# A transformer kernel in which TensorE multiplies an identity by constants between its stages, and the same without those multiplications

**Profile.** One profiled execution on the slowest core, in us unless ns is written; L12 is line 12 of the kernel. 1 busy time (PEld: TensorE's weight loads), 2 busy tenths in 40 slices (PEclk: granted clock), 3 DMA queues, 4 the chain that ended last, 5 costly groups with the idle time before them and its releaser, 6 DMA issues. The chain is left out here.

```text
span 2615.3 us, 33452 instructions
## 1 busy us (share of the span) xinstructions
PE 2470.1 (94%) x12826; PEld 2027.7 (78%) x12826; DVE 1796.7 (69%) x1938; ACT 1386.7 (53%) x1433; POOL 20.2 (1%) x41
## 2 busy tenths in 40 slices
PE   7999998896999999999999999998899999889998
PEld 5589996565878787878787878687769988776997
DVE  4454555555888888888888888666646666754675
ACT  4333333423777777777777777434444454343443
POOL 0000000000000000000000000000000000000000
PEclk9599999777999999999999999998989998988999
DMA  7045553005989898989898989431214553122451
GB/s 304 9 165 189 182 194 129 17 16 227 356 328 362 324 364 327 363 330 360 326 360 328 362 331 363 158 146 64 89 73 162 190 180 117 65 73 78 166 191 50
DMA packets 77578, 550.29 MB, mean 210 GB/s; under 512 B 8833, under 2 KB 8945, under 8 KB 12065
## 3 DMA queue, kind: packets, MB, share of 16 engines
q1 hardware_dynamic: 73856, 536.90, 55.1%
q0 software_dynamic: 3616, 11.92, 1.3%
HBM read 547.74 MB, written 1.05 MB: 210 GB/s over the span
## 5 line engine op out<-in xcount | busy, mean ns | idle before, releaser
L491 DVE TENSOR_TENSOR w_lo<-raw,w_hi 128x2048 fp32r<-128x2048 f32 x508 | 1161.0, 2291 | 523.1 <-ACT w_hi L486 522.7
L486 ACT CAST w_hi<-raw 128x2048 fp32r<-128x2048 f32 x508 | 968.9, 1909 | 666.6 <-PE bank L659 652.5
L659 PE MATMUL bank<-w_hi,xT_hi 128*128 128x512 f32 x1184 | 479.3, 405 | 13.7 <-DVE xT_lo L1501 8.0
L659 PE MATMUL bank<-w_lo,xT_hi 128*128 128x512 f32 x1184 | 472.0, 399 | 0.0
L659 PE MATMUL bank<-w_hi,xT_lo 128*128 128x512 f32 x1184 | 471.4, 398 | 0.0
L659 PE MATMUL bank<-xT_hi,w_hi 128*128 128x256 f32 x1344 | 382.6, 285 | 16.5 <-DVE xT_lo L1504 14.2
L659 PE MATMUL bank<-xT_hi,w_lo 128*128 128x256 f32 x1344 | 381.8, 284 | 0.0
L659 PE MATMUL bank<-xT_lo,w_hi 128*128 128x256 f32 x1344 | 381.8, 284 | 0.0
L659 PE MATMUL bank<-w_hi,aT_hi 128*128 128x512 f32 x864 | 346.6, 401 | 6.8 <-DVE aT_lo L1568 5.3
L659 PE MATMUL bank<-w_lo,aT_hi 128*128 128x512 f32 x864 | 341.3, 395 | 0.0
L659 PE MATMUL bank<-w_hi,aT_lo 128*128 128x512 f32 x864 | 341.1, 395 | 0.0
(11 more groups left out here) (296 smaller groups left out, 2070.8 us busy)
## 6 DMA issues: line engine op xcount, KB each, us to landing
raw<-in_wu_eg SPq DMA_DIRECT2D x112, 1024.0 KB, 5.2
raw<-in_wu_eu SPq DMA_DIRECT2D x112, 1024.0 KB, 5.1
raw<-in_wu_ed SPq DMA_DIRECT2D x112, 1024.0 KB, 5.4
raw<-in_wu_up SPq DMA_DIRECT2D x44, 1024.0 KB, 4.8
raw<-in_wu_ffn_gu SPq DMA_DIRECT2D x28, 1024.0 KB, 4.8
raw<-in_wu_in SPq DMA_DIRECT2D x28, 1024.0 KB, 4.8
raw<-in_wu_down SPq DMA_DIRECT2D x22, 1024.0 KB, 4.8
raw<-in_wu_ffn_d SPq DMA_DIRECT2D x14, 1024.0 KB, 4.9
```

Of the source, the lines that this page charges most:

```text
L486: nc.scalar.copy(w_hi[:, place(i), :], src).then_inc(*E.hi.mark("unit", i))
L491: nc.vector.tensor_tensor(w_lo[:, place(i), :], raw[:, i % RAW, :], w_hi[:, place(i), :].bitcast(F32), ALU.subtract) \
L659: mm = nc.tensor.matmul(o, l[i], r[j], start=(first and n == 0), stop=(last and n == 2), skip_group_check=not lone)
```

**Old kernel.**

| | before |
|---|---|
| median of 3 runs | 2617.29 us |
| span of the profiled execution | 2615.3 us |
| PE busy | 2470.1 us (94%) |
| PEld busy | 2027.7 us (78%) |
| DVE busy | 1796.7 us (69%) |
| ACT busy | 1386.7 us (53%) |
| L654, the multiplications of the identity | x160, 71.9 us busy, 603 ns each |

**Reference program.**

```python
# layers 0, 1
x = layer_norm(alpha * x + a.reshape(B, S, N_HEADS * HEAD_DIM) @ w_o[i], ln_mix_g[i], ln_mix_b[i])
if i % 2 == 0:
    f = swiglu(x, w_ffn_gate[j], w_ffn_up[j], w_ffn_down[j])
else:
    f = moe_swiglu(x, w_router[j], w_exp_gate[j], w_exp_up[j], w_exp_down[j])
x = layer_norm(alpha * x + f, ln_ffn_g[i], ln_ffn_b[i])
x = x + (p[i] @ w_ple_proj[i]) * jax.nn.sigmoid(x @ w_ple_gate[i])
```

**Patch.** The helper, with the wait inside it, and its calls are taken out; the waits of the stages themselves stay as they are.

```diff
-WARM_START, WARM_LN, WARM_PLE, WARM_RMS = 6, 8, 6, 10
...
-            def keep_warm(n, b):
-
-                if M.free[b].n:
-                    pe.wait_ge(M.free[b].sem, M.free[b].n)
-                for _ in range(n):
-                    nc.tensor.matmul(bank[b][:, :], ident, cst[:, 0:512], start=True, stop=True)
-
...
                 if L == 0:
                     pe.wait_ge(*consts.at())
-                    keep_warm(WARM_START, 6)
                     pe.wait_ge(*xs_ready.at("first"))
                 else:
-                    keep_warm(WARM_PLE, 0)
                     transposes((L, "in"), lambda t: x_ready.at(0, "ple", t))
...
                 linear("wo", L, 2, aT)
-                keep_warm(WARM_LN, 6)
                 transposes((L, "mix"), lambda t: x_ready.at(L, "mix", t))
...
-                keep_warm(WARM_LN, 6)
                 transposes((L, "ffn"), lambda t: x_ready.at(L, "ffn", t))
...
             for L in range(2, 4):
-                keep_warm(WARM_PLE if L == 2 else WARM_RMS, 0 if L == 2 else 6)
                 transposes((L, "in"), lambda t: prenorm.at(L, "in", t), True)
...
                 linear("wo", L, 2, aT)
-                keep_warm(WARM_RMS, 6)
                 transposes((L, "mix"), lambda t: prenorm.at(L, "mix", t), True)
```

**Predicted.** The prediction took the kernel to be bound by TensorE (94% busy). It summed 5 x 2.1 + 4 x 3.3 = 24 us, less 3 saved, allowing for absorption some 17 to 20 us: 2634 us, 8 in 10 between 2616 and 2648.

**Outcome.** The edit hardly moved the run time (+0.46%).

The kernel without the multiplications took 2629.05 us (median of 4 runs, 2626.85 to 2631.28) against 2617.74 us for the kernel before (4 runs, 2614.75 to 2618.2): ratio 1.0046, 95% interval 1.0032 to 1.006, slower by 11.3 us. The profiled executions have spans of 2625.3 us and 2615.3 us, 10.0 us apart, and the traces say where these lie.

A forecast was written before the change was run, and what follows sets the result against it.

The forecast's parts named there:

- The multiplications fill waits and hardly delay anything: Between stages: the filler waits on nothing new, hardly anything waits for it; at 395 us removal frees no time, idleness grows to 8.3 us.
- The clock falls in every idle stretch, and the transposes run at half rate: Between stages without filler: transposes of 1.9 to 2.3 us become about 4 in five places, 3.84 become about 7 in four.
- 2.1 us for each of the five transposing places of layers 0 and 1: Layers 0 and 1: slower transposes delay the next stage by 1.6 us, the longer low-clock stretch adds 0.5 us per place.
- the 3 us saved: Where transposes follow filler without a gap: at most some 2 us at 441.56 us, with one more place and the start perhaps 3.
- the start even: Program start: first multiplications about 1.8 us sooner, but perhaps at the low clock, so near even.
- The RMSNorm places cost 3.3 us each, 13.2 us: Four places of layers 2 and 3: slower transposes delay the next stage by 2.8 us, the longer low-clock stretch adds 0.5 us.
- a low stretch behind each that grows by 1 us: Behind the transposes: low-clock stretch grows on average from about 4 to 5 us, each microsecond costing half of one.
- Both high terms: The two loss terms: 5 x 2.1 us for places of layers 0 and 1, 4 x 3.3 us for the RMSNorm places.
- the allowance for stages that absorb some of it: Whole kernel: the summed loss was lowered to some 17 to 20 us for stages that VectorE or weights absorb.
- The rival, 2613 us,: Gaps: clock falls anyway but holds through the transposes without filler, only filler's delay goes: 2613 us; no separate chance given.

**Why the prediction was right, and where its sizes were off.**

**The main cause.** Without multiplications to fill the wait, TensorE stands idle for some 7 to 10 us ahead of the transposes of the four RMSNorm places (those of layers 2 and 3), its granted clock falls from full speed (2.4 GHz) to half (1.2 GHz) in that time, and the transposes take 5.2 to 6.8 us instead of 3.84 us. Hardly anything absorbs it: the wait behind them, until VectorE has split the result, is 3.45 to 3.48 us, and was 3.45 to 3.80 us. In these places VectorE multiplies each quarter of the transposed tile as it comes and splits all four only after the last, so a late last transpose delays the split in full. Timeline of VectorE after, at the second of them, where the transposes end at 1965.83 us:

```profile
1965.88 0.69 DVE L1622 TENSOR_TENSOR arena<-bank,prew 128x512 f32<-128x512 f32 x1 [0.59 <-PE bank L643]
1966.49 2.48 DVE L1490 TENSOR_TENSOR xT_lo<-arena,xT_hi 128x512 fp32r<-128x512 f32 x4
```

These four places and the stages behind them carry 8.6 of the 10.0 us between the profiled spans. Taken out there alone, the multiplications cost the whole loss (2629.7 us against 2618.34 us, ratio 1.0049, 1.0035 to 1.0062); taken out in the other six places alone they cost nothing (2617.84 us, ratio 0.9995). And what counts is whether TensorE works right ahead of the transposes, not how much it works in the gap: five multiplications in each RMSNorm place, run early, gave 2630.18 us; the same five, run right ahead of the transposes, gave 2618.91 us.

**"The multiplications fill waits and hardly delay anything": right.** Without them TensorE was busy for 51.9 us less, and the kernel took 11.3 us more. In the place after layer 0's feed-forward they used to run for 7.03 us and be followed by 1.32 us of idleness; without them the idleness is 8.18 us and the transposes start no sooner.

**"The clock falls in every idle stretch, and the transposes run at half rate": right in eight of the nine places that transpose, in two of them for a part of the transposes only.** In four of the five such places of layers 0 and 1 ("into layer 1" among them) they rose from 1.9 or 2.3 us to 3.5 to 3.7 us. Into layer 1, where only 2.21 us of idleness remain, they took 2.30 us at full clock (1.91 us before); there the clock fell just behind, in the product. In the RMSNorm places the forecast was about 7 us in each; 6.76 and 6.64 us came in two, 5.43 and 5.18 us in the others, where the clock came back within the transposes (0.50, then 0.81, then 1.00 into layer 2). The Trainium skill, "TensorE: Matmul & The Clock Gate", section "What's actually happening", says that the throttled state is the default and activity releases it. The traces agree: with the multiplications of the RMSNorm places alone taken out, the granted clock is 0.63 over a 10.2 us stretch nearly without work and 0.55 in the transposes behind it; with five of them run late it is 0.60 in them, and 1.00 in the transposes behind.

**The step that was furthest off: 2.1 us for each of the five transposing places of layers 0 and 1, 10.5 us in sum.** Less the 3 us saved and with the start even, that is 7.5 us for the six places outside RMSNorm; they came to 1.4 us. "Gap" is here the time from the last multiplication of one stage to the first product of the next, and "stage" the time from there to the next place. The transposes did lose 1.4 to 1.8 us in four of the five, but most of it had slack:
- After layer 0's feed-forward the product starts exactly as late as before, though the transposes end 1.4 us later: VectorE is busy meanwhile with the low part of a weight unit, 2.28 us from 404.88 us on, ahead of the split of the transposes in its program, so TensorE's wait shrinks from 3.81 to 2.42 us, by all that the transposes lose.
- In the two places ahead of the feed-forward and the experts the multiplications had delayed the transposes by 0.9 us; without them the transposes start that much sooner, the wait behind them shrinks by 0.5 us, and the gap grows by 0.38 and 0.22 us alone.
- Only the place ahead of layer 1's gate pays nearly in full, 1.28 us.

Timeline of VectorE after, in the first of these:

```profile
402.49 2.48 DVE L1588 SCALAR_TENSOR_TENSOR X<-R,small,vec 128x1024 f32<-128x1024 f32 x2
404.88 2.28 DVE L490 TENSOR_TENSOR w_lo<-raw,w_hi 128x2048 fp32r<-128x2048 f32 x1
407.08 2.48 DVE L1487 TENSOR_TENSOR xT_lo<-bank,xT_hi 128x512 fp32r<-128x512 f32 x4
```

**"The RMSNorm places cost 3.3 us each, 13.2 us": right in kind, too high.** They came to 8.6 us: 8.25 us in the gaps, where 11.2 were forecast, and 0.3 us in the stages behind, where 2.0 were. The forecast took half rate for all transposes in all four places, and a low stretch behind each that grows by 1 us. In two of the four the product started at full clock, and the stages behind were shorter than before (by 0.43 and 0.81 us); in the first of these it had started so in the kernel before too.

**"Some 3 us saved": won and given back.** Into layer 1 the gap shrank by 2.71 us, and at the start the first product came 2.18 us sooner. But the stages behind grew by 2.08 and 2.31 us. At the start the first 13 multiplications of the product ran at half rate; the "start near even" of the forecast was right, and the same holds between layers 0 and 1, where the product ran at the low clock from 449.69 to about 453 us. Timeline of PE at the start of the kernel after:

```profile
13.77 0.77 PE L651 MATMUL bank<-w_hi,xT_hi 128*128 128x512 f32 x1 [13.77 <-DVE w_lo L490]
14.34 0.63 PE L651 MATMUL bank<-w_lo,xT_hi 128*128 128x512 f32 x1
...
19.03 0.63 PE L651 MATMUL bank<-w_hi,xT_hi 128*128 128x512 f32 x1
19.46 0.48 PE L651 MATMUL bank<-w_lo,xT_hi 128*128 128x512 f32 x1
19.78 0.39 PE L651 MATMUL bank<-w_hi,xT_lo 128*128 128x512 f32 x1
```

**The total.** Forecast 2634 us (2616 to 2648), an increase of some 17 us; measured 2629.05 us, 11.3 us more. Both high terms err the same way, and the allowance for stages that absorb some of it was smaller than what was absorbed: the terms make 20.7 us after the 3 us saved, so 17 to 20 us allow for 1 to 4.

**The rival, 2613 us,** held that the clock falls anyway and the transposes keep their level. The first half is true for the products (the clock was 0.50 to 0.52 for about 6 us behind the place at 410 us, with the multiplications and without), the second is not: transposes at 1.00 with them, at 0.54 to 0.56 without, in two RMSNorm places.

What stays open: how the share of each single place would repeat. Where the clock changes within a gap differs between executions and kernels (into layer 3 the transposes took 5.18 us in one kernel without multiplications there and 6.79 us in the other), so what a single place costs may move by 1 to 2 us; the sum by groups of places is what the timed runs bear out. Why the clock falls at one moment of a gap and not at another is not shown.

**What to carry to other kernels.**

Multiplications whose results nobody reads can be worth their place when TensorE waits: judge them by what runs right behind the wait, and by whether that lies on the path that sets the end. Put them directly ahead of the work that is to run at full clock, for there 20 of them did as well as all 36, while early in the gap 20 did nothing measurable. And before they are counted on or taken out, ask in which places another engine is what the next stage waits for: six of the ten places here, taken together, gained nothing from them.

**What the runs showed of the hardware that was not expected.**

- A fall can follow a short idle stretch. In the variant with five multiplications early, TensorE was idle for 2.43 us ahead of the transposes into layer 2 instead of 1.57 us, and the clock fell after work had resumed: 1.00 in the idle stretch, 0.50 in the transposes soon after. They took 5.47 us, as much as behind 6.72 us of idleness in the kernel with none (5.43 us), where it was the first of them that ran at the low clock. Windows of that variant, the idle stretch and then the transposes:

```profile
1713.90:1716.30 2.40, 0.00 (x0) 0.00 (x0) 0.50 (x3) 1.80 (x4) 0.00 (x0) 1.00 0.98 413
1716.30:1718.00 1.70, 1.69 (x13) 1.69 (x14) 0.57 (x2) 0.00 (x0) 0.00 (x0) 0.87 1.05 443
1718.00:1720.00 2.00, 2.00 (x11) 2.00 (x11) 0.96 (x2) 0.88 (x2) 0.00 (x0) 0.50 1.01 426
```

- At the start of the program the records of the granted clock show 1.00, although multiplications of 128x512 take 0.63 us there until 19.03 us and 0.39 us from 19.78 us on. Behind layer 0 a multiplication of 128x512 takes the same 0.63 us at a recorded clock of 0.50 (450.10 to 453.00 us). So at the start the durations tell the clock, not its records. The window at the start, then the one behind layer 0:

```profile
15.00:20.00 5.00, 5.00 (x13) 3.87 (x13) 4.24 (x2) 1.90 (x1) 0.00 (x0) 1.00 1.01 419
450.10:453.00 2.90, 2.90 (x8) 2.31 (x7) 0.00 (x0) 0.00 (x0) 0.00 (x0) 0.50 1.02 432
```

- Five multiplications in each RMSNorm place, placed early (2630.18 us), were no better than none there (2629.7 us), although TensorE stood idle for 5.75 us instead of 10.04 us ahead of the transposes in three of them.
